# A hybrid S5 and attention layer: the product with W_o turned round, and pad, mask and bias rows issued from another engine

### What does this kernel compute?

```python
def _merge(x, y_ssm, z_a, o_attn, z_b, g_a, g_b, w_glu, b_glu, w_out_a, w_out_b, w_o):
    g = jax.nn.gelu(y_ssm, approximate=False)
    br_a = g * jax.nn.sigmoid(g @ w_glu + b_glu) * jax.nn.silu(z_a)
    br_b = o_attn * jax.nn.silu(z_b)
    mixed = jax.nn.sigmoid(g_a) * (br_a @ w_out_a) + jax.nn.sigmoid(g_b) * (br_b @ w_out_b)
    return x + mixed @ w_o
```

### Which lines change?

The product with W_o is turned round. A tile of mixed (128 features x 128 tokens) is now stationary and 512 columns of W_o stream; five token tiles fill five banks of PSUM. The output is made in four blocks of 512 features, and a unit of weights holds four of the sixteen feature tiles (k) for one block. For the first two k the first four token tiles are done before the fifth, whose bank the last unit before still holds. VectorE adds x to each token tile of a block by itself, and ScalarE's queue loads x and stores y in pieces of 128 x 512, token by feature. The unit loop is unrolled. Apart from this, the five stores of zeros and mask rows and the store of the bias rows are issued by SP, around the loads of weight units 4 and 5, and no longer by ScalarE.

```diff
@@ block.sync
-            with spe.Fori(2, U_G // 2 + 1) as i:
+            spe.wait_ge(prep, 5)
+            for kv in range(2):
+                spe.dma_start(k_scr[kv, 0:HD, 0:PAD], zeros[0:HD, :]).then_inc(pads_stored, 16)
+                spe.dma_start(k_scr[kv, HD:HD + 1, :], mask_row[:]).then_inc(pads_stored, 16)
+            spe.dma_start(v_scr[0:PAD, :], zeros[:]).then_inc(pads_stored, 16)
+            for p in range(2):
+                next_unit(4 + p, p)
+            spe.wait_ge(rel_copied, 1)
+            spe.dma_start(f_scr, fsb[:].unsqueeze(1).broadcast_to([16, QC, RELW])).then_inc(f_stored, 16)
+
+            with spe.Fori(3, U_G // 2 + 1) as i:
@@ block.tensor
-            def wo_unit(n, p, ready=None):
+            def wo_tile(p, k, t):
+                hi, lo = mix_tiles[0][k][:, P * t:P * t + P], mix_tiles[1][k][:, P * t:P * t + P]
+                c = (k % 4) * WB
+                for act, w in ((hi, w_hi), (hi, w_lo), (lo, w_hi)):
+                    last = nc.tensor.matmul(ps[:, t, :], act, w[p][:, c:c + WB],
+                                            start=(k == 0 and act is hi and w is w_hi),
+                                            stop=(k == KT - 1 and act is lo))
+                return last
+
+            def wo_unit(b, kg):
+                n = U_WO + 4 * b + kg
+                p = kg % 2
                 pe.wait_ge(w_split, n + 1)
-                pe.wait_ge(acc_free, n - 1)
-                product(acc4(p, 0), p, 0, KT, mix_tiles, ready).then_inc(proj_done, 1)
-
-            wo_unit(U_WO, 0, lambda k: pe.wait_ge(mix_split, k + 1))
-            wo_unit(U_WO + 1, 1)
-            with pe.Fori(1, 8) as i:
-                for p in range(2):
-                    wo_unit(U_WO + 2 * i + p, p)
+                if b == 0 and kg == 0:
+                    pe.wait_ge(acc_free, U_WO - 1)
+                    for k in range(2):
+                        pe.wait_ge(mix_split, k + 1)
+                        for t in range(4):
+                            wo_tile(p, k, t)
+                    pe.wait_ge(acc_free, U_WO)
+                    for k in range(2):
+                        last = wo_tile(p, k, 4)
+                    rest = range(2, 4)
+                else:
+                    rest = range(4 * kg, 4 * kg + 4)
+                for k in rest:
+                    if b == 0:
+                        pe.wait_ge(mix_split, k + 1)
+                    for t in range(TT):
+                        if b and k == 0:
+                            pe.wait_ge(y_free, TT * (b - 1) + t + 1)
+                        last = wo_tile(p, k, t)
+                        if k == KT - 1 and t < TT - 1:
+                            last.then_inc(y_tile, 1)
+                last.then_inc(proj_done, 1)
+
+            for b in range(4):
+                for kg in range(4):
+                    wo_unit(b, kg)
@@ block.scalar
-            act.wait_ge(rel_copied, 1)
-            load(f_scr, fsb[:].unsqueeze(1).broadcast_to([16, QC, RELW]), f_stored)
-            act.wait_ge(prep, 5)
-            for kv in range(2):
-                load(k_scr[kv, 0:HD, 0:PAD], zeros[0:HD, :], pads_stored)
-                load(k_scr[kv, HD:HD + 1, :], mask_row[:], pads_stored)
-            load(v_scr[0:PAD, :], zeros[:], pads_stored)
...
+            def store_y(b, t):
+                act.wait_ge(y_free, TT * b + t + 1)
+                act.dma_start(y_tok[t][:, WB * b:WB * b + WB], Yb[t][:]).then_inc(out_stored[t], 16)
+
+            for n in range(2, 16):
+                hi(U_WO + n, n % 2, (U_WO + n) // 2)
+                if n % 4 == 1:
+                    for t in range(TT):
+                        store_y(n // 4 - 1, t)
+                    for t in range(TT):
+                        act.wait_ge(out_stored[t], 16 * (n // 4))
+                        load_res(n // 4, t)
@@ block.vector
-            with dve.Fori(0, 8) as i:
-                for p in range(2):
-                    m = 2 * i + p
-                    dve.wait_ge(proj_done, U_WO + m + 1)
-                    dve.wait_ge(res_loaded[p], 16 * i + 16)
-                    v.tensor_tensor(halves(Eb[p][:]), acc4(p, 0), halves(Eb[p][:]), ALU.add).then_inc(acc_free, 1)
+            for b in range(4):
+                for t in range(TT):
+                    if t < TT - 1:
+                        dve.wait_ge(y_tile, (TT - 1) * b + t + 1)
+                    else:
+                        dve.wait_ge(proj_done, U_WO + 4 * b + 4)
+                    dve.wait_ge(res_loaded[t], 16 * b + 16)
+                    v.tensor_tensor(Yb[t][:], ps[:, t, :], Yb[t][:], ALU.add).then_inc(y_free, 1)
```

More of the change, by code:

```diff
@@ L33 @@
 HALF = TOK // 2
+TT = TOK // P
+WB = 512
 W = 1024
@@ L82, in build @@
           dskip, states, bglu, qg, kg, ckT, cv,
-          yT, h_prompt, h_sample, k_out, v_out):
+          x_tok, y_tok, h_prompt, h_sample, k_out, v_out):
     ctx = ExitStack()
@@ L181, in build @@
     Eb = [at(f"E{i}", E + 640 * i, [P, TOK]) for i in range(4)]
+    Yb = [at(f"Y{t}", E + WB * t, [P, WB]) for t in range(TT)]
     rinv = at("rinv", S, [P, TOK])
@@ L274, in build @@
         mix_done, mix_hi_done, mix_split = sem("mix_done"), sem("mix_hi_done"), sem("mix_split")
-        res_loaded = [sem(f"res_loaded{p}") for p in range(2)]
-        out_stored = [sem(f"out_stored{p}") for p in range(2)]
+        res_loaded = [sem(f"res_loaded{t}") for t in range(TT)]
+        out_stored = [sem(f"out_stored{t}") for t in range(TT)]
+        y_tile, y_free = sem("y_tile"), sem("y_free")
         def acc(p):
@@ L1083, in _, with load_res @@
                 mix_hi_tile(t)
-            def load_res(m, p):
-                act.dma_start(Eb[p][:], xT[ds(m, 1)].rearrange("a p n -> (a p) n")).then_inc(res_loaded[p], 16)
+            def load_res(b, t):
+                act.dma_start(Yb[t][:], x_tok[t][:, WB * b:WB * b + WB]).then_inc(res_loaded[t], 16)
             act.wait_ge(proj_done, U_WO)
@@ L1092, in _ @@
                     hi(U_WO + 1, 1, U_WO // 2)
-            for p in range(2):
[L1094 to L1109, removed]
+            for t in range(TT):
+                load_res(0, t)
+            def store_y(b, t):
[9 more added lines that the diff above has]
+                        load_res(n // 4, t)
+            for t in range(TT):
+                store_y(3, t)
+            for t in range(TT):
+                act.wait_ge(out_stored[t], 64)
         @block.vector
@@ L1596 @@
     ab = np.stack([cols(a["w_out_b"][0], HT, KT), cols(a["w_out_a"][0], HT, KT)], 2).reshape(KT, P, D)
+    w_o = a["w_o"][0].reshape(4, 4, P, 4, WB).transpose(3, 0, 2, 1, 4).reshape(KT, P, D)
     wts = np.concatenate([w_in[0:8], w_in[24:26], w_in[16:24], w_in[8:16], w_in[26:34], w_in[34:66],
-                          glu, ab, units(a["w_o"][0], KT, KT)], 0)
+                          glu, ab, w_o], 0)
     def by_state(t):
@@ L1617 @@
     data = {
-        "xT": x.T.reshape(KT, P, TOK), "gain": a["norm_gain"][0].reshape(KT, P).T, "wts": wts, "cst": cst,
+        "xT": x.T.reshape(KT, P, TOK), "x_tok": x.reshape(TT, P, D), "gain": a["norm_gain"][0].reshape(KT, P).T, "wts": wts, "cst": cst,
         "onehot": onehot, "rel_tab": a["rel_bias"], "sinks": a["attn_sinks"][0].reshape(8, 2).T, "sinks_s": a["attn_sinks"][0].reshape(2, 8).T,
@@ L1628 @@
     }
-    outs = {"yT": (KT, P, TOK), "h_prompt": (P, PAIRS, 2), "h_sample": (P, PAIRS, 2, SB),
+    outs = {"y_tok": (TT, P, D), "h_prompt": (P, PAIRS, 2), "h_sample": (P, PAIRS, 2, SB),
             "k_out": (P, 2 * P), "v_out": (P, 2 * P)}
@@ L1639 @@
     r = run_bass_kernel_spmd(nc, [arrays], core_ids=[0]).results[0]
-    y = r["out_yT"].reshape(D, TOK).T
+    y = r["out_y_tok"].reshape(TOK, D)
     hp = r["out_h_prompt"].reshape(2, NS, PAIRS, 2).transpose(3, 2, 0, 1).reshape(2, 1, 1, GROUPS, NS)
```

### What does the profiler show before the change?

The page is one execution under the profiler, slowest core; times in us unless marked ns, Lnnn a source line. Parts: engine busy times, 40 slices in busy tenths (PEclk is TensorE's granted clock), DMA queues, the critical chain, the costliest instruction groups (busy, mean ns, idle before and its releaser), DMA issues.

```text
span 1675.1 us, 27579 instructions
## 1 busy us (share of the span) xinstructions
PE 1606.0 (96%) x11119; PEld 1570.5 (94%) x11119; DVE 680.1 (41%) x1039; ACT 462.8 (28%) x560; POOL 492.3 (29%) x120
## 2 busy tenths in 40 slices
PE   7899986999999899999999999999999999899999
PEld 7899975999999899999999999998999999899999
DVE  7788864761688413213132131326721111600000
ACT  7311220221111134434344343335411111311110
POOL 4322312322332232222232322322433333333331
PEclk9999987999999899999999999999999999999999
DMA  7543339233322344445445454454343333233331
GB/s 257 136 144 122 115 123 161 83 115 124 118 99 91 115 126 114 137 118 127 124 118 135 121 129 116 123 171 164 120 139 122 122 122 122 79 120 120 121 122 39
DMA packets 162256, 208.33 MB, mean 124 GB/s; under 512 B 106354, under 2 KB 123554, under 8 KB 148516
## 3 DMA queue, kind: packets, MB, share of 16 engines
q1 hardware_dynamic: 45392, 123.82, 22.7%
q10 hardware_dynamic: 116820, 83.89, 19.0%
HBM read 162.27 MB, written 42.77 MB: 122 GB/s over the span
## 4 chain that ended last, share of the span: by engine, by line
PE 78%; DVE 13%; issue 4%; ACTq 3%; ACT 2%; DVEq 0%; DMA 0%; SPq 0%
PE ps L424 70%; DVE rc L1136 3%; DVE pt L1136 2%; ACTq L696 2%; DVE H L1136 2%; PE ps L582 1%; PE ps L596 1%; PE ps L576 1%; PE ps L575 1%; DVE ssum L1127 1%; DVE sq L1144 1%; PE ps L446 1%; DVE sq L1136 1%; DVE g_lo L1478 1%; DVE mix_lo L1545 1%
## 5 line engine op out<-in xcount | busy, mean ns | idle before, releaser
L391 POOL TENSOR_TENSOR w_lo<-raw,w_hi 128x2048 fp32r<-128x2048 f32 (+1 forms) x111 | 490.3, 4419 | 1157.0 <-ACT w_hi L693 1157.0
L424 PE MATMUL ps<-x_hi,w_hi 128*128 128x320 f32 x2112 | 492.7, 315 | 34.8 <-DVE E L1319 17.7
L424 PE MATMUL ps<-x_lo,w_hi 128*128 128x320 f32 x2112 | 484.7, 311 | 0.0
L424 PE MATMUL ps<-x_hi,w_lo 128*128 128x320 f32 x2112 | 484.1, 311 | 0.0
L693 ACT ACTIVATE w_hi<-raw 128x2048 fp32r<-128x2048 f32 (+1 forms) x111 | 196.8, 1776 | 787.7 <-PE ps L424 573.2
L424 PEld LDWEIGHTS ps<-x_hi,w_hi 128*128 128x128 f32 x2112 | 356.3, 190 | 40.6 <-DVE E L1319 18.7
L424 PEld LDWEIGHTS ps<-x_lo,w_hi 128*128 128x128 f32 x2112 | 356.8, 190 | 0.0
L424 PEld LDWEIGHTS ps<-x_hi,w_lo 128*128 128x128 f32 x2112 | 356.2, 189 | 0.0
L1319 DVE TENSOR_TENSOR E<-ps,rinv 128x640 f32<-128x640 f32 x58 | 47.6, 824 | 343.4 <-PE ps L424 328.7
L693 ACT ACT_TABLE_LOAD x76 | 97.5, 1283 | 115.2 <-issue 89.4
L424 PE MATMUL ps<-mix_hi,w_hi 128*128 128x320 f32 x512 | 118.0, 312 | 5.5 <-DVE mix_lo L1545 5.5
(11 more groups left out here) (200 smaller groups left out, 1699.8 us busy)
## 6 DMA issues: line engine op xcount, KB each, us to landing
raw<-in_wts SPq DMA_DIRECT2D x99, 1024.0 KB, 4.8
g_scr<-E ACTq DMA_DIRECT2D x32, 320.0 KB, 2.2
E<-g_scr ACTq DMA_DIRECT2D x32, 320.0 KB, 3.1
x_raw<-in_xT SPq DMA_DIRECT2D x16, 320.0 KB, 8.1
z_scr<-E ACTq DMA_DIRECT2D x16, 320.0 KB, 2.2
E<-in_xT ACTq DMA_DIRECT2D x16, 320.0 KB, 2.9
out_yT<-E ACTq DMA_DIRECT2D x16, 320.0 KB, 2.2
c_scr<-powers ACTq DMA_DIRECT2D x16, 256.0 KB, 4.0
```

The lines of the kernel that those rows point to most:

```text
L391: return nc.gpsimd.tensor_tensor(w_lo[p][:, cols], raw[p][:, cols], w_hi[p][:, cols].bitcast(F32), ALU.subtract)
L424: last = nc.tensor.matmul(outs[:, h, :], w[p][:, c:c + P], act[k][:, h * HALF:(h + 1) * HALF], start=(k == 0 and w is w_hi and act is hi), ...
```

### What were the times without the change?

| | |
|---|---|
| median of 3 executions | 1676.8 us (1675.88 to 1677.38) |
| the profiled execution's own time | 1676.86 us |
| its span | 1675.1 us |
| busy: TensorE, VectorE, ScalarE, GpSimd | 96%, 41%, 28%, 29% |
| matmuls of the product with W_o | 3 x 512 of 320 columns |

### What was predicted before the run?

TensorE, busy over 96% of the span, was taken to bound the kernel through matmuls and what starves them. 1676.8 - 16 (product) + 1 (end) - 8 (start) = 1654 us, 8 times in 10 between 1647 and 1663.

### Faster or slower?

Change in run time: -1.0%.

| | before | after |
|---|---|---|
| median | 1676.98 us (4 executions, 1675.88 to 1677.38) | 1659.88 us (4 executions, 1658.38 to 1660.38) |
| ratio to before | | 0.9897, 95% interval 0.9886 to 0.9909 |
| span of the profiled execution | 1675.1 us | 1657.8 us |

The kernel became 17.1 us faster. 1654 us were forecast, with a range of 1647 to 1663: the direction and the range held, the time came out 5.9 us longer.

The account below looks back on a forecast made before the run.

Parts of the forecast that it names:

- the product: Product with W_o, 233.7 us before: turned to 960 matmuls of 512 columns, it was to gain 16 us.
- the start: Moving DMA issues off ScalarE puts VectorE some 12 us ahead, ending TensorE's 6.4 us loss and part of clock loss: 8 us.
- Fewer, longer matmuls: Product with W_o: 960 matmuls of 512 columns at 226.5 ns, together 217.4 us, in place of 1,536 at 146.4 ns.
- the 13 ns: Part of each W_o matmul not streaming, taken as per instruction; if it grows with columns, 235 ns each and 1662 us.
- No starved start: Product's first unit needs four mixed tiles, not sixteen, each held 3.4 us; VectorE's 5.8 us block covered except some 0.3 us.
- The end: After the product: gives back about 1 us, five 256 KB stores queueing where one of 320 KB was left.
- the path behind that: Behind ScalarE's parameter exponentials: VectorE's recurrence work, then the evacuation unit 4 waits for, where TensorE loses 6.4 us.

### Why was the prediction right on the product and wrong on the start?

The main cause of the 17.1 us is the product with W_o: with the issues left on ScalarE and only the product turned, the kernel is 16.95 us faster. The stretch from its first matmul to its last fell from 233.7 to 217.83 us. That is two effects of nearly equal size.

- Fewer, longer matmuls. The forecast read 146.4 ns for a matmul of 320 columns, called 13 ns of it a cost of the instruction, and expected 226.5 ns for 512 columns. Measured: 190.0 us for 840 matmuls, 226.2 ns each, so 960 need 217.1 us where 1,536 needed 224.9: 7.8 us. That the 13 ns don't grow with the columns was an assumption; had they grown, a matmul would take some 235 ns. With the matmuls cut to 256 columns, 940 more of them cost 12.4 us, 13.2 ns each. The Trainium skill, "TensorE: Matmul & The Clock Gate", section "Wait — 56ns, not 53.3ns?", states a fixed cost per matmul beside N columns at 2.4 GHz, of about 2.5 ns. The form agrees with this trace; the size doesn't: here, with fp32r and a weight load for every matmul, it is 13 ns.
- No starved start. Before, the first unit would have consumed all sixteen mixed tiles within 14 us (96 matmuls of 146.4 ns), faster than VectorE made their low parts: TensorE was busy for 17.5 of 23 us, at a mean granted clock of 0.85. Now the unit needs four tiles, and TensorE is busy 23.0 of 23 us at 1.00, though VectorE takes 16.3 us for its last ten tiles. Of the 8.8 us lost there, 0.7 are left (217.83 against 217.1 us). The split of the 15.9 us between the two effects is read from the traces; the second wasn't run by itself.

The end was sized wrongly, by little. It was to cost 1 us because five stores of 256 KB would queue. From the last matmul to the end of the span it is 3.4 us, after 3.6 before: the last evacuation (the addition of x on VectorE) is 0.69 in place of 0.82 us, and the five stores came with the evacuations, 0.68 us apart, and each landed 2.1 to 2.3 us after its issue.

The step that failed is the start: "with VectorE some 12 us ahead the wait goes, and part of the clock loss: gain 8 us". With the issues put back on ScalarE the kernel is 16.95 us faster than before, with them moved 17.1. The difference, 0.15 us, is far inside their spread, and even the profiled executions differ by 1.6 us only; the move without the turned product wasn't run. TensorE's wait ahead of unit 4 went from 6.4 to 5.9 us, and its granted clock from 80 to 120 us stayed at 0.93. The chain of waits had shown 12.7 us of moved DMA issues on ScalarE (14.0 with two stores of u behind them), and the forecast took all of it as removable. Three things stood in the way.

- The next instruction of ScalarE, a store of u, waits for VectorE, which has it ready only at 57.6 us, in either kernel. The chain names only what came last, and here a second path ended just 3 us ahead of it.
- VectorE could not come 12 us ahead by any order of the others. It was busy itself until 57.7 us and waited only 5.7 us for the exponential; that is all there was to win on it.
- The transfer of the bias rows, 1 MB in rows of 1 KB for 13.9 us, was moved to SP and not away, and while it ran the second store of u took 3.60 us to issue on ScalarE, until 61.2 us (0.34 us with the transfer sent later). The exponential started 0.7 us earlier, not 12.

The Trainium skill, "DMA: Bandwidth & Descriptors", section "Issuing engines are not separate DMA queues", says that DMAs issued from ScalarE, SP or GpSimd run on the same 16 DMA engines and interleave, and that spreading them saves issue time alone. The traces agree: the u stores landed 11.3 and 10.9 us after their issue with SP's transfer in flight, and 2.2 us after it with the transfer sent later. They add that part of the issue time comes back too: with the bias rows sent at 70 us, the second u store was issued in 0.34 us and not 3.60, and another, 5.4 us behind the transfer's new place, took 3.76 us.

What the forecast said of the path behind that was sound: with the exponentials set ahead of the u stores VectorE goes on at 57.5 in place of 62.8 us, TensorE's wait of 5.9 us disappears, and the kernel takes 1655.3 us, 5.1 us less by the differences to before. So the gain of the start was there to be had by the order of ScalarE's instructions, though 5 us of it and not 8.

### What carries over to other kernels?

A stretch of one engine in the chain of waits is an upper bound of what its removal gives: look for what the next instruction waits for besides, when that is ready, and how long the engine that waits at the far end really stands idle, before you count it. An in-order engine should have the instruction that others wait for ahead of the one that itself waits. A product bound by TensorE gained twice here from being turned so that the long operand streams: fewer matmuls (13 ns each), and fewer activation tiles wanted per unit of time at its start.

### What did the runs show of the hardware that was not expected?

A DMA issue on one engine's queue was slowed by a transfer issued from another's, but not every issue. With 1 MB in rows of 1 KB in flight from SP, the first store of 320 KB on ScalarE was issued in 0.34 to 0.36 us, as without the transfer, and the second, 0.4 to 1.1 us behind it and while the first was still landing, took 3.60 to 4.10 us. It was so in the changed kernel, with the transfer sent later, and with the exponentials set first. Two such stores 1.1 us apart without the transfer took 0.34 to 0.36 us each, though the first, which lands 2.2 us after its issue, was still landing too. The same is seen within one queue: before, the five small stores of zeros and mask rows stood behind the bias rows on ScalarE and took 11.9 us to issue; sent by SP ahead of the bias rows they took 2.9 us. The transfer in the changed kernel, in the list of DMA issues from 40 to 75 us (count, KB, us to landing):

```profile
f_scr<-fsb SPq DMA_DIRECT2D x1, 1024.0 KB, 13.9
u_scr<-E ACTq DMA_DIRECT2D x2, 320.0 KB, 11.1
```

Whether it is the number of rows in flight, what the first store still has in its own queue, or the load of the DMA engines (busy share 0.90 from 57 to 62 us) that holds the issue, no run tells apart.

TensorE's cost per matmul beside streaming (columns at 2.4 GHz, granted clock 1.00) was nearly the same at three widths: 13.4 ns at 256 columns (230.23 us less twenty whole matmuls of 226.9 ns, over 1,880, is 120.0 ns), 13.1 ns at 320 (146.4 ns), and 12.9 ns at 512 (226.2 ns). Every one of these matmuls had a weight load of 128 columns of its own in the trace.
